# The query projection of attention as Strassen products, its mixed rows made beside the memory's values

## The chip, the cores and the metric

The kernel runs on one core of one Trainium2 chip. The metric is the time of one launch on the device, in microseconds (us). The engines are named as in the profile: PE (TensorE) multiplies, PEld is its weight load, DVE is VectorE, ACT is ScalarE, POOL is GpSimd, SP is the sync engine, whose queue issues most DMA transfers.

## What is computed

One layer of a decoder trunk, for 512 prompt tokens and 64 sample tokens (8 sequences of 8), model width 1024, all in float32. The part around the change, for the prompt (the samples have cached keys and values):

```python
h  = layer_norm(DEEPNORM_ALPHA * x + mixed @ w_o, ln1_g, ln1_b)
mk, mv = split(mem_prompt @ w_mem_kv)                # 256 memory tokens
xq = (h @ w_xq).reshape(B, L, X_HEADS, X_HEAD_DIM)    # 1024 x 1024 weights
sc = einsum('blhd,bmhd->bhlm', xq, mk) * X_HEAD_DIM ** -0.5
pr = softmax(sc)
xo = einsum('blhm,bmhd->blhd', pr, mv) @ w_xo
h  = layer_norm(DEEPNORM_ALPHA * h + xo, ln2_g, ln2_b)
ff = square(relu(h @ w_ff1)) @ w_ff2
y  = layer_norm(DEEPNORM_ALPHA * h + ff, ln3_g, ln3_b)
```

## The kernel before

**Layout.** Activations lie transposed: 1024 channels are 8 rows of 128 partitions, each row 576 tokens long (512 of the prompt, 64 of the samples), in two halves of 288 (`HALVES`). Weights come in chunks of 128 output channels by 1024 inputs (512 KB). To keep float32 accuracy, each operand is split into a rounded part (`hi`) and the rest (`lo`), and each product is made of three matmuls: hi by hi, hi by lo, lo by hi.

**How a chunk is made ready.** SP loads it into `raw` (two places) or `raw_third` (a third one, used by chunks 58 to 69). ACT copies it, rounding, into `whi` (`split`, 128x1024). POOL subtracts that from the loaded values into `wlo` (`lo_parts` and the loops beside it, 128x1024). PE waits for `lo_ready`. The semaphores `hi_ready`, `lo_ready` and `gemm_done` count chunks. All engines work in the order of their programs: a wait holds back whatever is written behind it.

**The stage around the change.** Chunks 56 to 63 give the memory's keys `mk`, one chunk at a time (24 matmuls of 256 columns). Chunks 64 to 71 give its values `mv`, two chunks at a time and for each half `mb` of the memory's tokens (24 matmuls). ACT takes each result out of PSUM (the copy to `mk` or `mv`, which counts up `taken[mb]`, on which PE's next use of that bank waits), and splits a later chunk. Beside it runs the first layer norm: DVE normalizes a row `res[:, j]` in four operations with one operand in PSUM (L2557), ACT applies gain and bias (`first_affine`: once into `h1_hi`, L1754, and twice, by halves, into PSUM banks 1 and 3, L1758), and DVE subtracts: `h1_lo` = bank - `h1_hi` (`first_lo`, L2549, two operations). `first_affine(j)` stands in ACT's program between the copies and the splits; in the values' stage rows 4, 5 and 6, and 7 come after the first copy of the first, second and third pair of chunks.

**The projection.** Chunks 72 to 79 (`C_XQ`) are multiplied at full depth: 8 chunks, 8 rows, 2 halves, 3 matmuls, that is 384 matmuls of 288 columns. ACT scales the result into `aq`. Then come the scores of attention (`scores(0)`, L1268), exponentials and so on; `C_XO` = 80 is the output projection.

**Strassen products already there.** The feed-forward part uses the scheme for its second matrix: a pair of chunks is cut into four blocks of 128x512 (two chunks, two halves of the depth), sums and differences of blocks are made by DVE (`sum_for`), split by ACT (`block_hi`, L1923) and POOL (L772), and seven products of half depth (12 matmuls of 288 columns each) replace eight.

## Time and profile before

| | |
|---|---|
| median of 3 runs | 1134.2 us (1133.99 to 1138.19) |
| the profiled execution | 1134.09 us |
| its span, first to last instruction | 1132.3 us |
| PE busy | 1098.4 us, 97% |
| DVE, ACT, POOL busy | 666.8, 488.0, 490.7 us |
| granted TensorE clock, mean | 0.992 of full speed |

The profiled execution lasted 1.8 us longer than its span, and is within 0.1 us of the median. Times in rows count from the start of the span. A matmul's recorded duration is longer than the distance to the next one, since matmuls overlap; the same holds, by about 0.1 us, on ACT and DVE. In a row "x2" is two instructions in one piece, and brackets hold the idle time before it and what ended it.

### The profile page before, as it was taken

The page shows a single profiled execution, that of the slowest core. Times are in us where ns is not written, and L with a number is a line of the kernel's source. Part 1 is how long each engine was busy: PE and PEld are TensorE (multiplying, and loading weights), DVE is VectorE, ACT ScalarE, POOL GpSimd, SP SyncE. Part 2 cuts the span into 40 slices and gives each one's busy share as a digit, 9 for nine tenths or more (in the row PEclk, how much of TensorE's full clock was granted, in tenths as well). Part 3 has the DMA queues.
Part 4 walks back from the last instruction along what each step waited for, and adds up shares of the span by engine and source line. Part 5 has one row for each costly group of instructions (what it writes and reads, how often), then busy time and mean ns, then how long its engine had stood idle before and what let it go on. Part 6 is the DMA issues. An engine that isn't in the chain of part 4 may idle for free.

```text
span 1132.3 us, 22856 instructions
## 1 busy us (share of the span) xinstructions
PE 1098.4 (97%) x9498; PEld 1049.9 (93%) x9498; DVE 666.8 (59%) x1190; ACT 488.0 (43%) x939; POOL 490.7 (43%) x306
## 2 busy tenths in 40 slices
PE   7999999999999999999999999997999999999995
PEld 7998878898899999999998689997999999999995
DVE  5888658774575525785202426758856856771137
ACT  6565315222234522236623425754356346435414
POOL 4433141011142434346642145635874784694503
PEclk9999999999999999999999999998999999999998
DMA  8224424001127322334455663212341251143102
GB/s 240 90 95 139 119 81 113 21 21 38 38 75 86 94 93 75 130 95 135 169 199 198 230 222 97 88 42 59 98 142 38 76 168 56 39 150 112 38 1 84
DMA packets 46868, 115.71 MB, mean 102 GB/s; under 512 B 15536, under 2 KB 18096, under 8 KB 46384
## 3 DMA queue, kind: packets, MB, share of 16 engines
q1 hardware_dynamic: 40880, 109.10, 30.4%
q10 hardware_dynamic: 5888, 5.18, 2.4%
q8 instruction: 75, 1.23, 0.5%
q14 instruction: 25, 0.20, 0.1%
HBM read 103.26 MB, written 7.53 MB: 98 GB/s over the span
## 4 chain that ended last, share of the span: by engine, by line
PE 86%; DVE 5%; ACT 5%; DMA 1%; issue 1%; SPq 1%; POOL 1%; ACTq 0%; DVEq 0%; POOLq 0%
PE bank L797 40%; PE bank L1430 14%; PE bank L1415 12%; PE bank L1384 5%; PE bank L1108 3%; PE bank L818 1%; PE bank L880 1%; PE bank L1298 1%; PE bank L1286 1%; SPq L630 1%; PE bank L1268 1%; ACT w_hi L1479 1%; DMA w_raw<-w 1%; ACT bank L1758 1%; PE bank L1051 1%
## 5 line engine op out<-in xcount | busy, mean ns | idle before, releaser
L731 POOL TENSOR_TENSOR w_lo<-w_raw,w_hi 128x1024 fp32r<-128x1024 f32 x68 | 168.2, 2475 | 346.5 <-ACT w_hi L1479 346.5
L797 PE MATMUL bank<-x_hi,w_hi 128*128 128x288 f32 x608 | 184.4, 303 | 0.0
L797 PE MATMUL bank<-x_lo,w_hi 128*128 128x288 f32 x608 | 179.6, 295 | 0.0
L797 PE MATMUL bank<-x_hi,w_lo 128*128 128x288 f32 x608 | 179.1, 295 | 0.0
L772 POOL TENSOR_TENSOR ff_lo_more<-ff_raw,ff_hi_more 128x512 fp32r<-128x512 f32 x91 | 128.5, 1436 | 66.8 <-ACT ff_hi_more L1923 66.8
L1479 ACT ACTIVATE w_hi<-w_raw 128x1024 fp32r<-128x1024 f32 x84 | 89.2, 1061 | 96.3 <-PE bank L797 63.2
L797 PEld LDWEIGHTS bank<-x_hi,w_hi 128*128 128x128 f32 x608 | 114.1, 188 | 5.8 <-issue 4.3
L797 PEld LDWEIGHTS bank<-x_hi,w_lo 128*128 128x128 f32 x608 | 114.5, 188 | 0.0
L797 PEld LDWEIGHTS bank<-x_lo,w_hi 128*128 128x128 f32 x608 | 114.3, 188 | 0.0
L772 POOL TENSOR_TENSOR ff_lo<-ff_raw,ff_hi 128x512 fp32r<-128x512 f32 x55 | 78.8, 1453 | 55.7 <-ACT ff_hi L1923 55.7
L1923 ACT ACTIVATE ff_hi_more<-ff_raw 128x512 fp32r<-128x512 f32 x91 | 53.7, 621 | 58.8 <-DMA ff_raw<-w 17.2
L2081 DVE SCALAR_TENSOR_TENSOR cv<-u,par,cv 128x512 f32<-128x512 f32 x120 | 62.4, 590 | 0.1
L2094 DVE SCALAR_TENSOR_TENSOR qkv<-qraw,par,qkv 128x512 f32<-128x512 f32 x36 | 44.9, 1247 | 10.5 <-ACT qkv L1512 10.5
L2568 DVE TENSOR_REDUCE sm<-bank 128x2 f32<-128x512 f32 x8 | 5.2, 686 | 66.4 <-PE bank L1268 66.4
L1923 ACT ACTIVATE ff_hi<-ff_raw 128x512 fp32r<-128x512 f32 x55 | 32.4, 621 | 24.2 <-DVE ff_raw L2746 5.7
L747 POOL TENSOR_TENSOR w_lo<-w_raw,w_hi 128x1024 fp32r<-128x1024 f32 x12 | 30.7, 2559 | 25.6 <-ACT w_hi L1479 25.6
L797 PE MATMUL bank<-z_hi,w_hi 128*128 128x288 f32 x128 | 37.9, 296 | 0.0
L797 PE MATMUL bank<-mixed_hi,w_hi 128*128 128x288 f32 x128 | 37.9, 296 | 0.0
L797 PE MATMUL bank<-h_hi,w_hi 128*128 128x288 f32 x128 | 37.9, 296 | 0.0
L797 PE MATMUL bank<-z_lo,w_hi 128*128 128x288 f32 x128 | 37.8, 295 | 0.0
L797 PE MATMUL bank<-mixed_lo,w_hi 128*128 128x288 f32 x128 | 37.8, 295 | 0.0
L797 PE MATMUL bank<-h_lo,w_hi 128*128 128x288 f32 x128 | 37.8, 295 | 0.0
(501 smaller groups left out, 3552.1 us busy)
## 6 DMA issues: line engine op xcount, KB each, us to landing
w_raw<-w SPq DMA_DIRECT2D x92, 512.0 KB, 3.6
ff_raw<-w SPq DMA_DIRECT2D x56, 512.0 KB, 3.7
kv<-kT SPq DMA_DIRECT2D x16, 512.0 KB, 7.6
kv<-v SPq DMA_DIRECT2D x16, 512.0 KB, 7.7
u<-u SPq DMA_DIRECT2D x32, 105.5 KB, 2.2
xraw<-xT SPq DMA_DIRECT2D x4, 576.0 KB, 7.6
sst<-sdelta SPq DMA_DIRECT2D x4, 512.0 KB, 5.9
sdelta_out<-sst ACTq DMA_DIRECT2D x4, 512.0 KB, 3.1
```

The lines of the kernel that those rows point to most:

```text
L731: nc.gpsimd.tensor_tensor(wlo[:, s], raw[:, s % RAW], whi[:, s].bitcast(f32), sub)\
L747: nc.gpsimd.tensor_tensor(w_lo(slot_of(c)), raw_of(c), w_hi(slot_of(c)).bitcast(f32), sub).then_inc(lo_ready, 1)
L772: nc.gpsimd.tensor_tensor(ff_w(b)[1], ff_from(b)[0], ff_w(b)[0].bitcast(f32), sub).then_inc(lo_ready, 1)
L797: ins = nc.tensor.matmul(bank[:, 0:b - a], lhsT=w[:, kb], rhs=cols_of(m, kb, a, b), start=(opens and i == 0 and j == 0), stop=(closes and ...
L1108: ins = T.matmul(bank[out, o:o + BLK], lhsT=a(r, hh, c), rhs=b(r, hh, c), start=True, stop=True)
L1384: ins = nc.tensor.matmul(bank[:, 0:c - a], lhsT=w[:, kb % 4], rhs=x_[:, kb, a:c], start=(opens and kb == first and j == 0), stop=(closes a ...
L1415: ins = nc.tensor.matmul(ff_bank(b), lhsT=w[:, i], rhs=x_, start=(i == j == 0), stop=(i == KB // 2 - 1 and j == 2))
L1430: ins = nc.tensor.matmul(ff_bank(b + p), lhsT=w[:, i], rhs=h2[part][p][:, 4 * h + i], start=(h == i == j == 0), stop=(h == 1 and i == 3 an ...
L1479: A_(w_hi(slot_of(c)), raw_of(c), ACT.Copy).then_inc(hi_ready, 1)
L1923: A_(ff_w(b)[0], src, ACT.Copy).then_inc(hi_ready, 1)
L2081: ins = V.scalar_tensor_tensor(dst, src(k), w, dst, mul, add)
L2094: V.scalar_tensor_tensor(qkv[:, j, PT], qraw[:, j, k:k + SEQ], pc("w_short", j * SHORT_K + k), qkv[:, j, PT], mul, add).then_inc(S("q_conv ...
```

## The change

The query projection becomes 28 Strassen products (4 pairs of chunks m and m+4, seven products k in the order `TURN` = 1, 5, 2, 6, 3, 7, 4), each of 12 matmuls of 288 columns. PE's new `q_product` takes the place of the two loops over `gemm`.

- **Rows.** `first_affine` now writes the affine row into `h1_hi` and, in place, into `res`. `first_lo` reads `res` in the place of the PSUM banks, and then mixes rows in place: one subtraction for j under 4, three for j of 4 and more. ACT rounds the mixed rows (`q_row_hi`: t1 to t4, 4 each), DVE makes their rests (`q_row_lo`).
- **Blocks.** The 28 blocks of 128x512 are made from pairs of chunks in `q_raw` (new, two chunks) and `raw`, in a ring of nine, seven ahead. DVE makes four sums a pair (`q_sum`), ACT rounds 28 blocks (`q_block_hi`), POOL makes 28 rests.
- **Results.** ACT copies product 1, DVE adds the others up into `aq` (`q_unit`, seven operations a pair, each with one operand in PSUM).
- **Order on ACT.** In the values' stage, the splits of chunks 72 to 75 are gone; t1 rows, t2 rows and the first five blocks stand between the copies of `mv`.
- **Loads and the chunks behind.** SP's loads of the pairs stand between those of the cached keys; the splits of chunks 80 to 83 move behind the products, two of them into attention.

The core of the diff:

```diff
+Q_BLOCKS, Q_RING, Q_AHEAD = 7 * PAIRS, 9, 7
...
+        def q_pair(m):
+            for e in range(2):
+                if m == 0:
+                    sp.wait_ge(lo_ready, chunk_count(TURNS3[-1]))
+                elif m == 1:
+                    sp.wait_ge(lo_ready, chunk_count(C_XQ - RAW + e))
+                else:
+                    sp.wait_ge(*q_lo(m - 2, 4 if e else 7))
...
-        lo_parts(C_XQ, C_XO + RING)
+        for b in range(Q_BLOCKS):
+            pool.wait_ge(hi_ready, C_XQ + b + 1)
+            nc.gpsimd.tensor_tensor(q_w(b)[1], q_from(b // 7, TURN[b % 7])[0], q_w(b)[0].bitcast(f32), sub).then_inc(lo_ready, 1)
...
+        def q_product(m, k):
+
+            b = q_block(m, k)
+            if b >= 8:
+                pe.wait_ge(*q_freed(b - 8))
+            elif b in (0, 2):
+                pe.wait_ge(taken[b // 2], (O_MEM + 2 * KB) // 2)
+            pe.wait_ge(*q_lo(m, k))
...
+        pe.wait_ge(*taken_at("c12", "q", PAIRS - 1))
...
             A_(h1[0][:, j], r, ACT.Identity, bias=pc("b1", j), scale=pc("g1", j))
-            if j:
-                act.wait_ge(*ln_step("ln1", "out", KB, WHOLE[0], j))
-            for h, half in enumerate(HALVES):
-                ins = A_(ps[1 + 2 * h][:, 0:HALF], res[:, j, half], ACT.Identity, bias=pc("b1", j), scale=pc("g1", j))
-            ins.then_inc(S("ln_aff"), 2)
+            A_(r, r, ACT.Identity, bias=pc("b1", j), scale=pc("g1", j)).then_inc(S("ln_aff"), 2)
...
+                    if i == 4:
+                        for t in range(PAIRS):
+                            q_row_hi("t1", t)
+                        for t in range(PAIRS - 1):
+                            q_row_hi("t2", t)
+                        q_block_hi(0)
+                    if i == 6:
+                        q_block_hi(3)
+                        q_block_hi(4)
...
+            if i == 4:
+                q_row_hi("t2", PAIRS - 1)
+                q_block_hi(1)
+                q_block_hi(2)
...
+        act.wait_ge(gemm_done, C_XQ)
+        for i in range(PAIRS):
+            q_row_hi("t3", i)
+        q_block_hi(5)
+        for i in range(PAIRS):
+            q_row_hi("t4", i)
+        q_block_hi(6)
...
             dve.wait_ge(*ln_step("ln1", "aff", KB, WHOLE[0], j + 1))
-            for h, half in enumerate(HALVES):
-                V.tensor_tensor(h1[1][:, j, half], ps[1 + 2 * h][:, 0:HALF], h1[0][:, j, half].bitcast(f32), sub)\
-                    .then_inc(S("ln_out"), 1)
+            for half in HALVES:
+                V.tensor_tensor(h1[1][:, j, half], res[:, j, half], h1[0][:, j, half].bitcast(f32), sub).then_inc(S("ln_out"), 1)
+            i = j % PAIRS
+            r11, r12, r21, r22 = (q_row(which, i) for which in ("11", "12", "21", "22"))
+            if j < PAIRS:
+                V.tensor_tensor(r11, r12, r11, sub).then_inc(S("hid_new"), 1)
+            else:
+                V.tensor_tensor(r12, r22, r12, sub).then_inc(S("hid_new"), 1)
+                V.tensor_tensor(r22, r22, r11, sub).then_inc(S("hid_new"), 1)
+                dve.wait_ge(*new_at("t2", "q", i))
+                V.tensor_tensor(r21, r21, r22, sub).then_inc(S("hid_new"), 1)
...
+        def q_sum(m, k):
+
+            a11, a12, a21, a22 = q_half(m, 0, 0), q_half(m, 0, 1), q_half(m, 1, 0), q_half(m, 1, 1)
+            if k == 5:
+                dve.wait_ge(*q_loaded(m, 1))
+                ins = V.tensor_tensor(a21, a21, a22, add)
+            else:
+                dve.wait_ge(*q_lo(m, {6: 1, 3: 5, 7: 6}[k]))
...
+        for t, sum_next in (("t1", (0, 5)), ("t2", (0, 6)), ("t3", (0, 3)), ("t4", (0, 7))):
+            q_sum(*sum_next)
+            for i in range(PAIRS):
+                q_row_lo(t, i)
```

What stands on the engines, as the two programs are built. DVE, in the values' stage, around the rests of row 4 (`h_lo` is `h1_lo`, `bank` is PSUM, `res` is in SBUF). Before:

```order
L2557 TENSOR_TENSOR res<-res,bank 128x288 x2
L2557 TENSOR_TENSOR res<-res,bank 128x288 [waits ln_norm] x2
L2549 TENSOR_TENSOR h_lo<-bank,h_hi 128x288 [waits ln_aff]
L2549 TENSOR_TENSOR h_lo<-bank,h_hi 128x288
```

Now:

```order
L2704 TENSOR_TENSOR res<-res,bank 128x288 x2
L2704 TENSOR_TENSOR res<-res,bank 128x288 [waits ln_norm] x2
L2688 TENSOR_TENSOR h_lo<-res,h_hi 128x288 [waits ln_aff]
L2688 TENSOR_TENSOR h_lo<-res,h_hi 128x288
L2694 TENSOR_TENSOR res<-res 128x288
L2695 TENSOR_TENSOR res<-res 128x288
L2697 TENSOR_TENSOR res<-res 128x288 [waits hid_new]
```

The two subtractions lost their operand in PSUM, and three more with both operands in SBUF stand between them and the next row's normalization.

ACT, from the third pair of the values' chunks to the end of that stage. Before:

```order
L1781 ACTIVATE mv<-bank 128x256 [waits gemm_done]
L1754 ACTIVATE h_hi<-res,par 128x576 [waits ln_norm]
L1758 ACTIVATE bank<-res,par 128x288 [waits ln_out]
L1758 ACTIVATE bank<-res,par 128x288
L1479 ACTIVATE w_hi<-w_raw 128x1024 [waits raw_loaded0,gemm_done]
L1781 ACTIVATE mv<-bank 128x256
L1479 ACTIVATE w_hi<-w_raw 128x1024 [waits raw_loaded1]
L1781 ACTIVATE mv<-bank 128x256 [waits gemm_done]
L1479 ACTIVATE w_hi<-w_raw 128x1024 [waits raw_loaded0,gemm_done]
L1781 ACTIVATE mv<-bank 128x256
```

Now:

```order
L1896 ACTIVATE mv<-bank 128x256 [waits gemm_done]
L1858 ACTIVATE h_hi<-res,par 128x576 [waits ln_norm]
L1859 ACTIVATE res<-res,par 128x576
L1877 ACTIVATE q_rows<-res 128x288 [waits hid_new] x7
L1888 ACTIVATE q_first_block<-q_raw 128x512 [waits raw_loaded2]
L1896 ACTIVATE mv<-bank 128x256 [waits gemm_done]
L1877 ACTIVATE q_rows<-res 128x288 [waits hid_new]
L1888 ACTIVATE w_hi<-q_raw 128x512 [waits gemm_done,sums]
L1888 ACTIVATE w_hi<-q_raw 128x512 [waits gemm_done,raw_loaded2]
L1896 ACTIVATE mv<-bank 128x256 [waits gemm_done]
L1888 ACTIVATE w_hi<-q_raw 128x512 [waits gemm_done,sums] x2
L1896 ACTIVATE mv<-bank 128x256 [waits gemm_done]
```

The last two copies to `mv`, which free banks 0 and 2 for PE, now stand behind rows and blocks that wait for DVE (`hid_new`, `sums`).

## Rows read from the trace of the kernel before

**Rows 1.** The page: busy us, share and instructions of each engine.

```profile
PE 1098.4 (97%) x9498; PEld 1049.9 (93%) x9498; DVE 666.8 (59%) x1190; ACT 488.0 (43%) x939; POOL 490.7 (43%) x306
```

**Rows 2.** Chain that ended last, 500 to 625 us: start, us, what.

```profile
546.61 0.99 ACT w_hi L1479
...
550.02 2.42 POOL w_lo L747
...
552.48 6.02 PE bank L1242 x48
558.51 51.11 PE bank L797 x384
```

**Rows 3.** The same chain over the whole span, feed-forward part.

```profile
872.62 44.63 PE bank L1415 x336
917.24 50.98 PE bank L1430 x384
```

**Rows 4.** Timeline of DVE: start, us, line, operation, out<-in, forms.

```profile
462.50 0.76 DVE L2519 SCALAR_TENSOR_TENSOR res<-x_lo,res 128x576 f32<-128x576 f32 x1
463.30 2.84 DVE L2499 TENSOR_TENSOR lns<-lns,res 128x576 f32<-128x576 f32 x1
```

**Rows 5.** Timeline of POOL at the same moment.

```profile
462.64 2.88 POOL L731 TENSOR_TENSOR w_lo<-w_raw,w_hi 128x1024 fp32r<-128x1024 f32 x1 [4.00 <-ACT w_hi L1479]
```

**Rows 6.** Single lines: ns min/median/max of one, first and last start.

```profile
L2549 DVE TENSOR_TENSOR h_lo<-bank,h_hi x16: 445/449/460, 529.3 to 552.0; 128x288 fp32r<-128x288 f32 x16
...
L2784 DVE TENSOR_TENSOR fresh<-fresh x12: 447/1543/1552, 749.8 to 971.2; 128x288 f32<-128x288 f32 x12
...
L747 POOL TENSOR_TENSOR w_lo<-w_raw,w_hi x12: 2351/2414/2887, 488.2 to 550.0; 128x1024 fp32r<-128x1024 f32 x12
...
L772 POOL TENSOR_TENSOR ff_lo_more<-ff_raw,ff_hi_more x91: 1268/1406/1786, 772.1 to 1070.4; 128x512 fp32r<-128x512 f32 x91
...
L1923 ACT ACTIVATE ff_hi_more<-ff_raw x91: 613/617/637, 771.4 to 1067.5; 128x512 fp32r<-128x512 f32 x91
```

**Rows 7.** Timeline of ACT in the memory's stage.

```profile
529.49 1.05 ACT L1479 ACTIVATE w_hi<-w_raw 128x1024 fp32r<-128x1024 f32 x1
530.44 0.85 ACT L1754 ACTIVATE h_hi<-res,par 128x576 fp32r<-128x576 f32 x1
531.19 1.10 ACT L1758 ACTIVATE bank<-res,par 128x288 f32<-128x288 f32 x2
...
538.25 0.37 ACT L1781 ACTIVATE mv<-bank 128x256 f32<-128x256 f32 x1
```

**Rows 8.** Timeline of POOL in the memory's stage (chunks 65, 68 and 69).

```profile
530.61 2.42 POOL L747 TENSOR_TENSOR w_lo<-w_raw,w_hi 128x1024 fp32r<-128x1024 f32 x1 [2.13 <-ACT w_hi L1479]
...
541.45 2.41 POOL L747 TENSOR_TENSOR w_lo<-w_raw,w_hi 128x1024 fp32r<-128x1024 f32 x1 [2.39 <-ACT w_hi L1479]
543.81 2.38 POOL L747 TENSOR_TENSOR w_lo<-w_raw_third,w_hi 128x1024 fp32r<-128x1024 f32 x1
```

**Rows 9.** Timeline of DVE: two rows normalized, one row, two rests in SBUF.

```profile
525.83 3.01 DVE L2557 TENSOR_TENSOR res<-res,bank 128x288 f32<-128x288 f32 x8
...
530.05 1.54 DVE L2557 TENSOR_TENSOR res<-res,bank 128x288 f32<-128x288 f32 x4
...
751.51 0.82 DVE L2765 TENSOR_TENSOR hid_t_lo<-fresh,hid_t_hi 128x288 fp32r<-128x288 f32 x2
```

**Rows 10.** Waits from 740 to 780 us: us in total, times, longest.

```profile
PE bank L1415 <- DVE hid_lo L2765: 7.2, 1, 7.2
```

**Rows 11.** Stages: us, busy (x) of PE, PEld, DVE, ACT, POOL, clock, DMA, GB/s.

```profile
770.00:777.20 7.20, 0.00 (x0) 0.00 (x0) 6.17 (x9) 3.27 (x8) 4.14 (x3) 0.63 0.38 100
777.20:781.00 3.80, 3.80 (x16) 3.80 (x17) 3.30 (x9) 2.44 (x6) 0.57 (x1) 0.50 0.22 87
```

**Rows 12.** Timeline of ACT in attention, third head.

```profile
632.19 0.47 ACT L1809 ACTIVATE att_p<-bank,sm 128x256 f32<-128x256 f32 x1 [3.79 <-DVE sm L2577]
```

**Rows 13.** Timeline of DVE in attention, third head.

```profile
634.36 1.22 DVE L2583 TENSOR_TENSOR att_p<-att_p,sm 128x1024 f32<-128x1024 f32 x1
```

More of the change, by code:

```diff
@@ L674, in _, with late_weights @@
             sp.dma_start(raw_of(c), A["w"][c]).then_inc(raw_loaded[raw_at(c)[0]], 16)
-        weights(C_XQ, C_XQ + 4)
+        def q_pair(m):
[6 more added lines that the diff above has]
+                    sp.wait_ge(*q_lo(m - 2, 4 if e else 7))
+                dst, sem = (raw[:, e], raw_loaded[e]) if m % 2 else (q_raw[:, e], raw_loaded[RAW])
+                sp.dma_start(dst, A["w"][C_XQ + m + PAIRS * e]).then_inc(sem, 16)
+        def late_weights(first, last):
+            for c in range(first, last):
+                sp.wait_ge(lo_ready, chunk_count(c) - RAW)
+                sp.dma_start(raw[:, c % RAW], A["w"][stored_at(c)]).then_inc(raw_loaded[c % RAW], 16)
+        q_pair(0)
+        q_pair(1)
         sp.wait_ge(*ln("ln1", "res", KB, KB))
@@ L683, in _ @@
                         .then_inc(S(f"kv_loaded{pair}"), 16)
-                    if r == pair == 0 and i in (0, 2):
-                        weights(C_XQ + 4 + 2 * i, C_XQ + 8 + 2 * i)
-        weights(C_XO + 4, C_FF)
-        for c in range(C_FF, LATE):
-            sp.wait_ge(lo_ready, c - RAW + 1)
-            sp.dma_start(raw[:, c % RAW], A["w"][stored_at(c)]).then_inc(raw_loaded[c % RAW], 16)
+                if r == 0:
+                    q_pair(2 + pair)
+            if r == 0:
+                late_weights(C_XO, C_XO + RING)
+        late_weights(C_XO + RING, LATE)
         for r in range(2 * PAIRS * (QUARTERS - 1) + PAIRS):
@@ L756, in h2_lo @@
             nc.gpsimd.tensor_tensor(h2[1][i][:, j], res[:, j, HALVES[i]], h2[0][i][:, j].bitcast(f32), sub).then_inc(S("ln_out"), 1)
-        pool.wait_ge(gemm_done, C_XO)
+        for c in range(C_XO, C_XO + RING):
+            lo_part(c)
+        pool.wait_ge(*q_done(PAIRS - 1, TURN[-1]))
         pool.wait_ge(S("att_p"), X_HEADS)
@@ L1774, in _, with q_row_hi, q_block_hi @@
                 first_affine(i - 4)
+        def q_row_hi(t, i):
+            act.wait_ge(*new_at(t, "q", i))
+            A_(q_part(t, i)[0], q_row(Q_ROW[t], i), ACT.Copy).then_inc(S("hid_hi"), 1)
+        def q_block_hi(b):
+            m, k = b // 7, TURN[b % 7]
+            src, ready = q_from(m, k)
+            act.wait_ge(*ready)
+            if b >= Q_RING:
+                act.wait_ge(gemm_done, C_XQ + b - Q_RING + 1)
+            elif b:
+                act.wait_ge(gemm_done, C_XQ - (2 if b <= RING else 0))
+            A_(q_w(b)[0], src, ACT.Copy).then_inc(hi_ready, 1)
         for i in range(0, KB, 2):
@@ L1845, in _ @@
         flipped(1)
+        for s in range(2, RING):
+            act.wait_ge(gemm_done, C_XQ + Q_BLOCKS - 7 + 2 * s)
+            split(C_XO + s)
         exps(2)
@@ new lines, in q_unit, with scaled, done @@
+        def q_unit(m):
+            r11, u, v = row_of_step(m, "11"), row_of_step(m, "21"), row_of_step(m, "22")
+            def scaled(out, k, old):
+                dve.wait_ge(*q_done(m, k))
+                V.scalar_tensor_tensor(out, ps[q_block(m, k) % 8][:, 0:HALF], X_DIM ** -0.5, old, mul, add)\
+                    .then_inc(S("banks_taken"), 1)
+            def done(name):
+                dve.wait_ge(*taken_at(name, "q", m))
+            dve.wait_ge(*hi_at("p1", "q", m))
+            q_sums_ahead(q_block(m, 1))
+            q_sums_ahead(q_block(m, 5))
+            scaled(aq[:, m, T1], 2, r11)
+            q_sums_ahead(q_block(m, 2))
+            scaled(u, 6, r11)
+            done("u")
+            scaled(v, 5, u)
+            q_sums_ahead(q_block(m, 6))
+            done("v")
+            scaled(aq[:, m, T2], 3, v)
+            q_sums_ahead(q_block(m, 3))
+            scaled(aq[:, m + PAIRS, T2], 7, v)
+            scaled(u, 7, u)
+            q_sums_ahead(q_block(m, 7))
+            done("u7")
+            scaled(aq[:, m + PAIRS, T1], 4, u)
+            q_sums_ahead(q_block(m, 4))
@@ L2564, in _ @@
+        T1, T2 = HALVES
+        dve.wait_ge(*lo_at("t4", "q", PAIRS - 1))
+        for m in range(PAIRS):
+            q_unit(m)
         ch = own
```

139 lines of the change are left out of this document (104 added, 35 removed).

## The prediction

> **What bounds the kernel now.** The page comes first: PE is busy 97% of the span [rows 1], so the time is PE's work plus its few gaps. The chain that ended last shows the stretch of the change: the last pair of the memory's values at 552.48, then the projection, 384 matmuls in 51.11 us, 133 ns each, ending at 609.62 [rows 2]. What releases the values' last pair is POOL's rest of chunk 71, that waits for the rest of chunk 70, that waits for ACT's split at 546.61 [rows 2]. So ahead of the projection PE is not the bound: ACT, with POOL behind it, is. Then I read the timelines of ACT, POOL and DVE there, since the change adds work to all three.
>
> **The gain.** 28 products of 12 matmuls are 336 in the place of 384. The same scheme in the feed-forward part takes 44.63 us for 336, beside 50.98 for 384 [rows 3]. The term is 51.1 - 44.6 = -6.5 us, if PE never waits in it.
>
> **What two operands in SBUF cost on DVE.** Before, the rests of a row read PSUM: 16 of them, 445 to 460 ns, none slower, though POOL works beside them (L2549) [rows 6]. With both operands in SBUF it is otherwise. At 462.50 such an operation runs; POOL starts at 462.64 and is recorded 2.88 us where it needs 2.35 at the least; DVE's next, at 463.30, takes 2.84 us where 0.76 is its own, and ends 0.6 us after POOL's end at 465.52 [rows 4 to 6]. So one engine waits for the other's whole instruction, and between two of DVE's in a row POOL gets its turn. For 288 columns the same shows as 447 ns or 1543 ns beside a 128x512 of POOL (L2784) [rows 6]. The Trainium skill, in "SBUF — State Buffer", section "Who interferes with whom", states the same against this change: a DVE instruction with two SBUF inputs contends with a GpSimd instruction that reads SBUF, and the second one blocks fully. By the page and by the rows the walk below comes out alike; without such waiting it comes out as the second rival.
>
> The change puts 16 rests and 16 mixes with both operands in SBUF into the memory's stage, then 16 rests of mixed rows and 4 sums before the first unit is fed. I walk the stage with these distances from start to start: DVE 0.37 us for 288 columns, 1.5 for a row normalized [rows 9], some 0.6 for 128x512; ACT 0.76 for an affine of 576, so 1.5 for both where it was 0.76 + 1.1, 0.95 for a split, 0.3 for a copy to `mv` [rows 7], 0.37 for a row (taken like DVE's), 0.53 for a block of 0.62 (L1923) [rows 6]; POOL 2.35 for a chunk, 1.28 for a block [rows 6].
>
> **The memory's stage.** Up to row 0 nothing moves. POOL's rest of chunk 65 runs from 530.35 to 532.7. DVE's rests of row 1 are ready at 531.8: the first waits to 532.7, the second ends at 533.4, POOL takes chunk 66 (asked for at 533.1) to 535.8, the mix of row 1 ends at 536.2 and row 3 is normalized at 537.7. ACT, which would have reached the affine of row 3 at 535.7, starts it at 537.7. After rests and mix of row 2, row 4 is ready at 541.2; the affine of row 4 stands before the split of chunk 68, so that is done at 543.8 where before POOL could start on it at 541.45 [rows 8]. DVE's five operations of row 4 now meet POOL's chunks 68 and 69 in turn: one before, one between, three behind, with 68 ending at 546.5 and 69 at 549.2 (before 546.2, 543.81 + 2.38 [rows 8]). Row 6 is normalized at 551.9 only, its affine ends at 553.5, the split of chunk 70 follows at 553.5 (before 546.6 [rows 2]), and the rest of chunk 71 ends at 559.7 (before 552.4 [rows 2]). PE's last pair runs from 559.7 to 565.5, against 558.5. **Term: +7.0 us.** The bounds: without waits on DVE, the shorter affines bring the end to 557.0 (-1.5 us); with one more POOL instruction of 2.4 us before row 6, +9.4. I take +7.0, since each of its waits is one of the kind of rows 4.
>
> **The first unit.** Product 1's bank is freed by the copy to `mv` behind blocks 1 and 2 on ACT. Block 1 needs the first sum, and DVE reaches it at 564.5, after the mixes of row 7. Blocks to 566.3, copy to 566.6: product 1 starts at 566.7, 1.2 us after the values. Products 1 and 5 run to 569.9. The third, k = 2, needs bank 2, whose copy stands behind block 4 on ACT, that behind the sum for k = 3 on DVE, that behind the rests of t1 and t2, which take turns with POOL's blocks 1, 2 and 3 of 1.28 us. I get the sum at 573.1, the block at 573.7, the copy at 574.0: PE waits 4.2 us. Behind it, t3 and t4 rows and their blocks are late by 0.4 and 1.1 us, and the second unit's block for k = 5 by 0.7. **Terms: +1.2, +4.2, +2.2.** Bounds: nothing, and twice this. The one like event in the trace is the start of the feed-forward's products, where PE stood 7.2 us for the rest of a mixed row [rows 10], between my sum of 7.6 and nothing, near the sum.
>
> The clock matters here little. In that gap of 7.2 us the granted clock fell, and the first 3.8 us behind it ran at 0.50, the 1.2 GHz level, 16 matmuls at 0.24 us [rows 11]. If it falls in my gap of 4.2 us, some 15 matmuls cost 0.1 us more each, 1.5 us, but the waits behind it shrink by as much; I count 0, and 2 in the range. The Trainium skill, in "TensorE: Matmul & The Clock Gate", on the warmup, also has the clock halved by idleness; the rows bear that out, and whether 4.2 us is enough no row shows.
>
> **The units behind.** POOL needs 7 blocks of some 1.45 us a unit, 10.2 of 11.15; DVE's seven additions have an operand in PSUM. In the feed-forward part the same load did not stop PE [rows 3]. Nothing is added.
>
> **The end and attention.** Scores wait for the addition of product 3, two products before the last, and the last addition, one of 288 columns, runs while PE multiplies the scores: nothing. Two splits of chunks 82 and 83 (1.9 us) fall into ACT's wait of 3.79 us before the third head's exponentials [rows 12], and POOL's 4.7 us behind them end about when DVE starts on that head at 634.36 [rows 13]; 0, at most 1. SP has the loads of pairs 2 and 3 behind waits for POOL's blocks, and behind them chunks 80 to 83 and the next cached keys and values, which wait for the scores anyway; all come in time by my walk.
>
> **Sum.** -6.5 + 7.0 + 1.2 + 4.2 + 2.2 = +8.1, and 0.2 for the odd ends between instructions: +8.3. The profiled execution of 1134.1 us becomes 1142.4; it equals the median of 1134.2 within 0.1.
>
> **The rivals.** First, the values' stage holds, and only the start of the products costs: if DVE's operations slip between POOL's, or ACT's slack of some us takes up the delay, then -6.5 and the 7.2 us of rows 10 give 1134.8. For it: before, POOL waited 2.39 us for ACT ahead of chunk 68 alone [rows 8], so it has gaps to slip into. Against it: POOL's chunks follow one another just where row 4's five operations fall. Second, not slower but clearly faster: operations with both operands in SBUF hardly meet POOL; this decides as soon as the copy behind block 4 is done by 560. Then the values end at 557.0, the products follow without a gap, -1.5 - 6.5: 1126.1, or 1127.6 without the shorter affines. Against it: rows 4 and 6. Third, slower still: POOL's blocks, each held up by a sum, take 1.79 us, their longest [rows 6], and with nine places PE falls behind them: 28 x 1.79 = 50.1 in the place of 44.6, +5.5, less what the first unit's waits cover: 1147.
>
> **Chances.** The forecast 0.50 (1138 to 1146 by its bounds of some 4 us on either side), the first rival 0.22 (1132 to 1138), the second 0.18, the third 0.10. What a measurement can tell from no change is 0.5%, 5.7 us. Faster by more than that, under 1128.5: the second rival and a bit of the first, 0.20. Slower, over 1139.9: most of the forecast and the third, 0.54. Within: 0.26. The range from 1127.5 to 1147 leaves out most of the second rival and half of the third.
>
> **What would show it.** Right: rests of rows (the new `h_lo<-res,h_hi`) with durations up to 2.8 us, PE idle before pairs three and four of the values, the values ending near 565, a gap of some 4 us before the third product, then some 33.5 us (three quarters of 44.6) for the last 21 products. Wrong in the first step: the values ending by 559, the rests at 0.45 us. Wrong in the second: the first unit of 84 matmuls in 11.2 us. Wrong in the third: gaps of PE in units two to four.

## The result, and the profile after

The changed kernel takes 1140.9 us (median of 8 runs, 1140.07 to 1142.6) where the kernel before takes 1134.5 beside it (8 runs): a ratio of 1.0047, 95% interval 1.0035 to 1.0059. The prediction was 1142.4, slower, in a range from 1127.5 to 1147. The profiled execution has a span of 1138.9 us, where before had 1132.3, +6.6.

The page, part 1, of the changed kernel answers to [rows 1]:

```profile
PE 1097.6 (96%) x9450; PEld 1046.4 (92%) x9450; DVE 731.9 (64%) x1266; ACT 495.6 (44%) x955; POOL 514.1 (45%) x326
```

To split the 6.6 us I use three marks, which I read in every run below: DVE's first normalization of row 0 (the stage's start), PE's first matmul of the projection, and PE's first matmul of the scores. Before they stand at 525.83 [rows 9], 558.34 and 609.46 us; after at 527.23, 564.68 and 616.08.

| | stage's start | start to projection | projection to scores | scores to end |
|---|---|---|---|---|
| before | 525.8 | 32.5 | 51.1 | 522.8 |
| after | 527.2 | 37.5 | 51.4 | 522.8 |

So 1.4 us of the 6.6 lie ahead of the stage, 4.9 between its start and the projection, and 0.3 in the projection itself, which has 48 matmuls fewer. From the scores on nothing differs. The 1.4 us are not the change's. Stage rows of 150 to 160 us (busy us and count of PE, PEld, DVE, ACT, POOL; then clock, DMA share, GB/s), first of before, then of after:

```profile
150.00:160.00 10.00, 9.63 (x122) 6.71 (x126) 4.67 (x15) 1.03 (x2) 3.78 (x2) 1.00 0.05 19
```

```profile
150.00:160.00 10.00, 9.73 (x99) 5.85 (x98) 4.29 (x14) 0.64 (x2) 3.78 (x2) 0.83 0.01 2
```

There the code is the same, yet the clock was 0.83 and 99 matmuls are recorded where 122 were. In other executions below it is 0.66 (the stage then starts at 529.0 to 530.3 us, in a version of the kernel before too), 0.83 again (527.1) or 1.00 (525.5 to 526.4). It differs from one profiled execution to the next, so I compare stages from their own start.

In the memory's stage it is DVE that the reader has to watch. Its timeline after (start, us, line, out<-in; in brackets the wait ahead):

```profile
533.21 1.64 DVE L2688 TENSOR_TENSOR h_lo<-res,h_hi 128x288 fp32r<-128x288 f32 x2
534.77 2.67 DVE L2692 TENSOR_TENSOR res<-res 128x288 f32<-128x288 f32 x1
537.36 1.53 DVE L2704 TENSOR_TENSOR res<-res,bank 128x288 f32<-128x288 f32 x4
...
546.30 2.54 DVE L2697 TENSOR_TENSOR res<-res 128x288 f32<-128x288 f32 x1
548.76 1.53 DVE L2704 TENSOR_TENSOR res<-res,bank 128x288 f32<-128x288 f32 x4
```

And POOL's at the same time:

```profile
534.47 2.65 POOL L828 TENSOR_TENSOR w_lo<-w_raw_third,w_hi 128x1024 fp32r<-128x1024 f32 x1 [0.31 <-ACT w_hi L1583]
537.21 2.50 POOL L828 TENSOR_TENSOR w_lo<-w_raw,w_hi 128x1024 fp32r<-128x1024 f32 x1
544.91 3.61 POOL L828 TENSOR_TENSOR w_lo<-w_raw,w_hi 128x1024 fp32r<-128x1024 f32 x1 [5.20 <-ACT w_hi L1583]
```

The mix at 534.77 starts 0.3 us behind POOL's rest of a chunk, takes 2.67 us and ends 0.3 us behind POOL's end at 537.12. The mix at 546.30 takes 2.54 us where the same line takes 0.46 without POOL, and there POOL too is longer: 3.61 us for 2.4, for it had waited for DVE's operations first: four of them ran through from 544.71 to 546.26 us while it stood. The normalization of row 6 begins at 548.76 only, and ACT hands the delay on (ACT's timeline):

```profile
538.93 0.87 ACT L1858 ACTIVATE h_hi<-res,par 128x576 fp32r<-128x576 f32 x1 [1.80 <-DVE res L2704]
542.26 0.87 ACT L1858 ACTIVATE h_hi<-res,par 128x576 fp32r<-128x576 f32 x1 [1.43 <-DVE res L2704]
...
550.33 0.87 ACT L1858 ACTIVATE h_hi<-res,par 128x576 fp32r<-128x576 f32 x1 [2.50 <-DVE res L2704]
551.10 0.85 ACT L1859 ACTIVATE res<-res,par 128x576 f32<-128x576 f32 x1
551.87 1.04 ACT L1583 ACTIVATE w_hi<-w_raw 128x1024 fp32r<-128x1024 f32 x1
```

The split at 551.87 stood at 546.61 before [rows 2]; 1.4 of the 5.3 us are the later start. PE's waits in and behind the stage (its timeline, lines with a wait of 0.2 us or more):

```profile
540.97 0.36 PE L1327 MATMUL bank<-w_hi,mem_hi 128*128 128x256 f32 x1 [0.64 <-ACT mv L1896]
545.15 0.39 PE L1327 MATMUL bank<-w_hi,mem_hi 128*128 128x256 f32 x1 [1.07 <-ACT mv L1896]
551.11 0.39 PE L1327 MATMUL bank<-w_hi,mem_hi 128*128 128x256 f32 x1 [2.81 <-POOL w_lo L828]
564.68 0.40 PE L1346 MATMUL bank<-h_hi,q_first_block 128*128 128x288 f32 x1 [0.31 <-ACT mv L1896]
571.55 0.40 PE L1346 MATMUL bank<-h_hi,w_hi 128*128 128x288 f32 x1 [3.44 <-ACT mv L1896]
583.13 0.50 PE L1346 MATMUL bank<-q_rows,w_hi 128*128 128x288 f32 x2 [0.22 <-POOL w_lo L831]
```

The 3.44 us ahead of the third product are the wait for the copy that frees bank 2; ACT has it behind block 4, which waits for a sum of DVE:

```profile
570.60 0.63 ACT L1888 ACTIVATE w_hi<-q_raw 128x512 fp32r<-128x512 f32 x1 [2.51 <-DVE q_raw L2722]
571.14 0.37 ACT L1896 ACTIVATE mv<-bank 128x256 f32<-128x256 f32 x1
```

And behind both long waits the clock fell (stage rows as above; the second and the last row show parts of the stretches above them at 0.50, the level of 1.2 GHz):

```profile
551.00:556.00 5.00, 4.89 (x28) 4.90 (x29) 4.97 (x11) 3.66 (x7) 3.06 (x3) 0.66 0.68 236
553.00:555.50 2.50, 2.50 (x14) 2.50 (x13) 2.50 (x5) 1.16 (x3) 2.50 (x2) 0.50 0.84 341
...
571.50:576.00 4.50, 4.45 (x24) 4.45 (x25) 2.91 (x6) 2.80 (x9) 1.74 (x2) 0.68 0.12 51
573.50:576.00 2.50, 2.50 (x13) 2.50 (x12) 1.47 (x4) 1.34 (x4) 0.64 (x1) 0.50 0.22 92
```

So the 4.9 us of the memory's stage are two things. PE's waits are 4.83 us (0.64, 1.07, 2.81 and 0.31) where before had 1.35 (1.12 and 0.23): 3.5 us. The other 1.4 us are matmuls at the low clock behind the wait of 2.81 us, which stand 0.21 us apart in the place of 0.12. Most of these 1.4 us cost nothing of their own: POOL's rest of chunk 71 ended at 557.96 only, and the last pair of the values started at 558.45, so that without the fall of the clock PE would have waited there for all but 0.45 us of them.

### The profile page after: what moved, and what is told of

Its sections match the earlier page's. It is cut to its first block, busy times and chain, and to the rows that moved or that the text cites. A ratio compares the mean times of both kernels' runs of the same rounds, so it can differ in the third digit from the quotient of the medians.

```text
span 1138.9 us, 22883 instructions
## 1 busy us (share of the span) xinstructions
PE 1097.6 (96%) x9450; PEld 1046.4 (92%) x9450; DVE 731.9 (64%) x1266; ACT 495.6 (44%) x955; POOL 514.1 (45%) x326
## 4 chain that ended last, share of the span: by engine, by line
PE 42%; DVE 4%; POOL 2%; ACT 2%; issue 0%; DMA 0%; ACTq 0%; DVEq 0%
PE bank L1534 13%; PE bank L1519 10%; PE bank L882 8%; PE bank L1488 5%; PE bank L1346 2%; PE bank L1401 1%; PE bank L1389 1%; PE bank L1371 1%; POOL w_lo_more L835 0%; POOL ff_lo_more L857 0%; POOL ff_lo L857 0%; POOL w_lo L831 0%; PE bank L931 0%; DVE ff_raw L2963 0%; ACT att_p L1945 0%
## 5 line engine op out<-in xcount | busy, mean ns | idle before, releaser
L812 POOL TENSOR_TENSOR w_lo<-w_raw,w_hi 128x1024 fp32r<-128x1024 f32 x56 | 140.0, 2502 | 312.9 <-ACT w_hi L1583 312.9
L1583 ACT ACTIVATE w_hi<-w_raw 128x1024 fp32r<-128x1024 f32 x76 | 80.5, 1061 | 83.3 <-PE bank L882 63.2
L828 POOL TENSOR_TENSOR w_lo<-w_raw,w_hi 128x1024 fp32r<-128x1024 f32 x12 | 32.1, 2682 | 28.1 <-ACT w_hi L1583 28.0
L882 PE MATMUL bank<-z_hi,w_lo 128*128 128x288 f32 x128 | 37.6, 294 | 0.0
L882 PE MATMUL bank<-mixed_hi,w_lo 128*128 128x288 f32 x128 | 37.6, 294 | 0.0
L2129 ACT ACTIVATE fresh<-bank 128x288 f32<-128x288 f32 x48 | 17.1, 409 | 46.5 <-PE bank L1534 46.5
```

Of the source, the lines that this page charges most:

```text
L812: nc.gpsimd.tensor_tensor(wlo[:, s], raw[:, s % RAW], whi[:, s].bitcast(f32), sub)\
L828: nc.gpsimd.tensor_tensor(w_lo(slot_of(c)), raw_of(c), w_hi(slot_of(c)).bitcast(f32), sub).then_inc(lo_ready, 1)
L882: ins = nc.tensor.matmul(bank[:, 0:b - a], lhsT=w[:, kb], rhs=cols_of(m, kb, a, b), start=(opens and i == 0 and j == 0), stop=(closes and ...
L1583: A_(w_hi(slot_of(c)), raw_of(c), ACT.Copy).then_inc(hi_ready, 1)
```

## The experiments

Theory A: an operation of DVE with both operands in SBUF and an instruction of POOL wait for one another, whole instructions long; ACT, DVE and POOL each work in order, so the delay runs on from one to the next until PE. The rivals: the delay is the added work or the dependences themselves (theory B), or the place of single copies in ACT's order (theory C). Each run's time stands beside runs of the kernel before on the same chip. The medians of before were 1135.0, 1135.0, 1135.1 and 1135.0 us for the four groups of runs. The changed kernel itself was timed only beside the 1134.5 above, so a distance from its 1140.9 us goes across groups. Line numbers in the diffs are left out.

**One operand in PSUM.** The rests and mixes of the stage read a bank in the place of the row; what it holds is not the row, so the kernel leaves the true rests and mixes out.

```
-  V.tensor_tensor(h1[1][:, j, half], res[:, j, half], h1[0][:, j, half].bitcast(f32), sub)
+  V.tensor_tensor(h1[1][:, j, half], ps[1 + 2 * h][:, 0:HALF], h1[0][:, j, half].bitcast(f32), sub)
...
-  V.tensor_tensor(r11, r12, r11, sub)
+  V.tensor_tensor(r11, bank, r11, sub)
```

> The changed kernel, but the 16 rests of rows and the 16 mixes of the memory's stage read one operand from PSUM bank 1 or 3 (old contents, so rests and mixed rows are other numbers); count, size and order of the operations are unchanged. Theory A (an operation with two SBUF operands waits for POOL's whole instruction): none of the 32 takes over 0.5 us, the memory's values end 4 to 6 us earlier than in the changed kernel, the third product hardly waits, 1129 to 1133 us. Rival B (the delay is DVE's and ACT's added work itself): the values end within 1 us of the changed kernel's, 1139 to 1141 us.

Measured: 1133.1 us, ratio 0.9981 (0.9966 to 0.9997), 7.8 us under the changed kernel, as theory A has it. PE's waits in the values' stage are 0.26 and 0.17 us; ahead of the third product 1.90 stay.

**The kernel before with the same operands.** Affine in place, rests from `res`, no mixes, 384 matmuls.

```
-  for h, half in enumerate(HALVES):
-      ins = A_(ps[1 + 2 * h][:, 0:HALF], res[:, j, half], ACT.Identity, bias=pc("b1", j), scale=pc("g1", j))
+  A_(r, r, ACT.Identity, bias=pc("b1", j), scale=pc("g1", j)).then_inc(S("ln_aff"), 2)
...
-  V.tensor_tensor(h1[1][:, j, half], ps[1 + 2 * h][:, 0:HALF], h1[0][:, j, half].bitcast(f32), sub)
+  V.tensor_tensor(h1[1][:, j, half], res[:, j, half], h1[0][:, j, half].bitcast(f32), sub)
```

> The kernel before with one part of the change: the affine row goes into res in place, and the 16 rests read it from there in the place of PSUM; no Strassen. Theory A: rests with durations up to 2.8 us, the shorter affines (0.3 us a row) are given back, 1133 to 1137 us. Rival B: rests stay at 0.45 us and ACT's shorter affines show, 1132 to 1133 us.

Measured: 1134.6 us, 1.0002 (0.9986 to 1.0017). Groups of DVE by shape, 526 to 558 us (busy us, mean ns of one; idle time ahead), first of before, then of this run:

```profile
L2549 DVE TENSOR_TENSOR h_lo<-bank,h_hi 128x288 fp32r<-128x288 f32 x16 | 6.6, 452 | 8.4 <-ACT bank L1758 8.4
```

```profile
L2545 DVE TENSOR_TENSOR h_lo<-res,h_hi 128x288 fp32r<-128x288 f32 x16 | 15.0, 984 | 1.9 <-ACT res L1755 1.9
```

The waiting is there, 16 x (984 - 452) = 8.5 us of it, and costs little: DVE had 8.4 us of idle time to put it in. By the trace the stage is 0.9 us longer than before (33.4 for 32.5; PE waits 1.18 and 1.52 us where it waited 1.12 and 0.23), which the median doesn't show. That it is the mixes on top, 16 operations more, that use this cover up, is the reading that fits; no run has the mixes without the products behind them.

**Norms first.** DVE normalizes all eight rows, then makes rests and mixes.

```
+  dve.wait_ge(*new_at("t1", "q", i))
...
+  LEAD = 8
-  for j in range(KB):
-      for i, op in enumerate((sub, mul)):
+  for j in range(KB + LEAD):
+      for i, op in enumerate((sub, mul)) if j < KB else ():
...
-      if j:
-          first_lo(j - 1)
-  first_lo(KB - 1)
+      if j >= LEAD:
+          first_lo(j - LEAD)
```

> The changed kernel with DVE normalizing all eight rows before the first rest and mix. Theory A: rests and mixes still wait for POOL, but no affine of ACT, and so no split, waits for them: PE's values end at most 1 us later than in the kernel before, 1131 to 1136 us. Rival B (ACT's own added work delays the values): they end as in the changed kernel, 1139 to 1141 us.

Measured: 1139.1 us, 1.0040 (1.0024 to 1.0056): A's time was missed. Its mechanism was there, PE's waits for POOL's chunks went down to 0.57 and 0.26 us, but two others stood behind them (PE's timeline):

```profile
551.78 0.39 PE L1327 MATMUL bank<-w_hi,mem_hi 128*128 128x256 f32 x1 [0.26 <-POOL w_lo L828]
558.40 0.58 PE L1327 MATMUL bank<-w_hi,mem_hi 128*128 128x256 f32 x1 [3.49 <-ACT mv L1896]
569.63 0.61 PE L1346 MATMUL bank<-h_hi,w_hi 128*128 128x288 f32 x1 [3.47 <-ACT mv L1896]
```

The first is new: ACT's copy of a bank stands behind three t2 rows, each of which waits 1.3 to 1.5 us for a mix. I had followed the splits and not the copies.

**The copy ahead.** ACT makes blocks 3 and 4 behind the two last copies to `mv`.

```
-                    if i == 6:
-                        q_block_hi(3)
-                        q_block_hi(4)
...
+        q_block_hi(3)
+        q_block_hi(4)
```

> The changed kernel with the last copy of the memory's values ahead of blocks 3 and 4 on ACT. The wait of 3.4 us before the third product goes in either theory. Theory A (behind it stands the chain of sums, blocks and row rests on DVE, ACT and POOL, that ends at the 13th product): the gap moves to products four to seven and the time falls by under 1.5 us, 1139.5 to 1141 us. Rival C (the copy is what costs): 3.4 us and the clock's 1.6 us come back, 1136 to 1137.5 us.

Measured: 1139.4 us, 1.0040 (1.0025 to 1.0056), hardly under the changed kernel, whose stages it has to 0.1 us: theory A, 0.1 us under its range, and C is out. The wait of 3.44 us became two:

```profile
571.00 0.40 PE L1346 MATMUL bank<-h_hi,w_hi 128*128 128x288 f32 x1 [1.06 <-POOL w_lo L831]
575.03 0.85 PE L1346 MATMUL bank<-q_rows,w_hi 128*128 128x288 f32 x2 [2.17 <-POOL w_lo L831]
```

The copy was only the last link: the sums and blocks behind it are late by themselves.

**Copies and rows early.** On ACT, behind the memory's last product: copies, t3 rows, block 3, t4 rows, blocks 4 to 6.

```
-        q_block_hi(5)
+        q_block_hi(3)
         for i in range(PAIRS):
             q_row_hi("t4", i)
+        q_block_hi(4)
+        q_block_hi(5)
```

> ScalarE's order alone: behind the memory's last product come the copies of its two banks, then the four t3 rows, block 3, the four t4 rows, blocks 4, 5, 6 (changed kernel: blocks 3 and 4, copies, t3 rows, block 5, t4 rows, block 6). The run with the copies alone moved ahead turned the third product's 3.4 us of waiting for the copy into 1.1 and 2.2 us of waiting for GpSimd's rests of blocks, whose source is a weight sum that stands on VectorE behind rests which wait for ScalarE's rows. Theory A (one chain through ScalarE, VectorE and GpSimd, each in its own order): rows earlier bring the sums and blocks 3 to 6 forward, the gaps between 568 and 580 us fall from 3.4 to under 1.5 in all, TensorE's clock keeps its level there, 1137 to 1139 us. Theory B (the sums are late because of VectorE's own rests and mixes, not because of ScalarE's order): the gaps stay at 3 us or more, 1139.5 to 1141.

Measured: 1140.4 us, 1.0037 (1.0024 to 1.0049). By the median B, but the gaps between A's and B's: 1.28 and 1.29 us, 2.6 together. Projection to scores is 49.3 us for 51.4. The median shows half a microsecond of these 2 and the ratio 1.1 us (1.0037 for 1.0047, of 1135); with an interval of 1.4 us to either side the run can't say how much of them reaches the time.

**Banks, with right values.** ACT writes the affine to banks 1 and 3 as before, for rows 0 to 3 the second half to an SBUF tile too, and waits for DVE's last mix of the row ahead.

```
+  act.wait_ge(*new_at("t1" if j <= PAIRS else "t4", "q", (j - 1) % PAIRS))
...
+  A_(ps[1 + 2 * h][:, 0:HALF], res[:, j, half], ACT.Identity, bias=pc("b1", j), scale=pc("g1", j))
...
-  V.tensor_tensor(r12, r22, r12, sub)
-  V.tensor_tensor(r22, r22, r11, sub)
+  V.tensor_tensor(r12, b3, fresh[:, 1, i], sub)
+  V.tensor_tensor(r22, b3, r11, sub)
```

> The whole computation, right in every value, with the first run's cure: ScalarE writes the affine to PSUM banks 1 and 3, as in the kernel before, and for rows 0 to 3 the second half to an SBUF tile too; every rest and every mix of VectorE then reads one operand from PSUM and one from SBUF. Price: ScalarE has 4 more operations of about 0.5 us, and from row 1 on waits for VectorE's last mix of the row ahead. Theory A (VectorE's operations with both operands in SBUF wait for GpSimd's whole instruction): as in the first run the long rests (2.5 to 5 us) go, the values' stage has gaps under 1 us in all, 1133 to 1136 us. Theory B (the first run gained because its mixes no longer waited for ScalarE's in-place affine or for one another, a dependence, not a lock): the dependences are all back here, so 1139 to 1141.

Measured: 1138.1 us, 1.0023 (1.0011 to 1.0036), between the two forecasts: 2.8 us under the changed kernel. DVE's long operations are gone, but ACT, with more to do and a wait for DVE in each row, now splits late: PE waits 1.41 and 1.44 us for POOL's rests that stand behind such splits.

**Banks, copies and rows early**, the edits of the two runs above together.

> The kernel with one operand from PSUM and ScalarE's order with copies and rows early, together; values all right. Theory A: the values' stage as with the banks alone, and the third product's gap (1.9 us in the first run) goes too, since the rows are free as soon as the memory's product is done: 1130 to 1133.5 us, under the kernel before (1134.5). Theory B (the two cures take away the same wait): no better than the banks alone, within 0.7 us of it.

Measured: 1134.0 us, 0.9990 (0.9980 to 1.0000). Far from B's 1138.1, half a microsecond over A's range. Groups of DVE, 526 to 562 us, of this run:

```profile
L2697 DVE TENSOR_TENSOR h_lo<-bank,h_hi 128x288 fp32r<-128x288 f32 x16 | 6.6, 452 | 6.3 <-ACT fresh L1864 3.7 <-ACT bank L1867 2.5
```

The rests are back at 452 ns. Of all versions of the changed kernel with right values this is the best, 6.9 us under it, and level with the kernel before.

**Norms first, copies ahead of t2 rows too**, operands in SBUF: the edits of the third run and of "copies and rows early", and besides:

```
-                        for t in range(PAIRS - 1):
-                            q_row_hi("t2", t)
                         q_block_hi(0)
...
-                q_row_hi("t2", PAIRS - 1)
+                for t in range(PAIRS):
+                    q_row_hi("t2", t)
```

> Norms ahead of all rests and mixes on VectorE (as in the third run), copies and rows early on ScalarE behind the memory's product, and in the values' third pair ScalarE's copy of the second bank ahead of the four t2 rows, block 0 kept ahead of it. All operands stay in SBUF. The third run had lost what it won to one wait of 3.5 us: that copy stood behind t2 rows that wait for VectorE's mixes. Theory A (the delay is a chain through in-order queues, and moves to the next item that stands behind it): the 3.5 us go, and the third product's 3.5 us shrink; what stays is VectorE's own delay by GpSimd at the first products, 1134 to 1137. Theory B (VectorE's delay of some 10 us is fixed, and first products wait for its rests in any order): 1138 to 1140.

Measured: 1137.4 us, 1.0020 (1.0007 to 1.0034), 0.4 over A's range. The wait of 3.49 us went and a longer one came for the next copy behind the same t2 rows:

```profile
562.21 0.61 PE L1346 MATMUL bank<-h_hi,q_first_block 128*128 128x288 f32 x1 [4.95 <-ACT mv L1896]
```

**Splits first, with banks.** As the last version with banks; besides, ACT makes the affines of rows 4 and 6 behind the splits of their pair, and the third pair's second copy ahead of the t2 rows.

```
-                    for j in ((4,), (5, 6), (7,), ())[i // 2]:
+                    for j in ((), (5,), (7,), ())[i // 2]:
...
                 split(c + RING + 1)
+                first_affine(4 + i)
```

> Values all right. The run with banks and early rows, and two more changes of ScalarE's order in the values' stage: the affines of rows 4 and 6 behind the two weight splits of their pair instead of ahead, and the copy of the third pair's second bank ahead of the t2 rows (block 0 kept ahead of it). In the run with banks and early rows TensorE waited 1.42 and 1.43 us for GpSimd's rest of the third and fourth pair's first chunk, since ScalarE had split it at 543.3 and 550.8 us, 2.1 and 3 us after TensorE was through with the slot, behind those affines (the second behind a wait of 1.32 us for VectorE). Theory A (in that run ScalarE's order is what is left of the loss): both gaps go, the rows are late by 2 us at no cost, 2.9 us less than that run's 1134.0: 1130 to 1132.5. Theory B (the affines are now late for VectorE, and the first products wait for their rests or for t2's rows instead): 1133.5 to 1135.

Measured: 1135.0 us, 1.0001 (0.9988 to 1.0013): theory B. One of the two waits went, the other is 1.15 us, since the affine of row 5 now waits for DVE ahead of the second pair's splits, and 2.6 us came back at the third product and the one behind it, whose sums stand behind the rests and mixes of row 7.

**Splits first, operands in SBUF**, and **the same with one operand in PSUM**. These two differ in the operand of the 32 rests and mixes that lies in PSUM in the second, and in nothing else (the first experiment's edit; as there, what the bank holds is not the row). Counts, order and semaphores are the same. They ran on two chips, each beside the kernel before (1135.1 and 1135.0 us).

> The same orders on ScalarE (splits ahead of the affines of rows 4 and 6, copies, rows and block 0 early) with all operands of the rests and mixes in SBUF, as in the changed kernel: it differs from the run just above in the banks alone. Theory A (VectorE's long operations bind: some 10 us lost to GpSimd's instructions between the first rest and the first product): the values' stage loses its gaps, but the first or third product waits 3 us or more for what VectorE makes late, 1135.5 to 1139. Theory B (ScalarE's order was the whole loss, and the long operations are covered): 1130 to 1133, no more than 1 us above the run just above.

> As the run with the splits ahead of the affines and all operands in SBUF (1139.4 us), but the 16 rests of rows and the 16 mixes read their first operand from PSUM banks 1 and 3, whose content is not the row: the values of the rests and mixes are left wrong, the number, size and order of all instructions and all waits are the same. It differs from that run in where the first operand lies, and in nothing else. Theory A (an operation of VectorE with both operands in SBUF waits out GpSimd's instruction; that is what the changed kernel loses in the memory's stage): no gap over 1 us for TensorE up to the first product, the first product 5 us or more earlier against the stage's start, 1129 to 1132.5, below the kernel before. Theory B (the waits of TensorE come from ScalarE's order and from the number of its instructions, whatever VectorE does): 1137 or more.

Measured: 1139.4 us, 1.0049 (1.0034 to 1.0064), and 1133.2 us, 0.9976 (0.9960 to 0.9991): 6.2 us for the place of one operand by the medians, 8.3 by the two ratios, and 8.6 by the stages below. By their times both are A, 0.4 and 0.7 us over its ranges; B is excluded by 6.4 us or more in the one and 3.8 in the other. In the second A's mechanism holds as well (no gap over 0.24 us before the first product). In the first the loss came elsewhere than A had put it: the values' stage didn't lose its gaps, and neither the first nor the third product waited. PE waits 3.64 us for ACT's copy ahead of the values' last product, since the copy stands behind the affine of row 7, which waits 5.04 us for a row that DVE normalizes late (PE's timeline, then ACT's):

```profile
550.39 0.38 PE L1327 MATMUL bank<-w_hi,mem_hi 128*128 128x256 f32 x1 [1.89 <-ACT mv L1896]
561.91 0.58 PE L1327 MATMUL bank<-w_hi,mem_hi 128*128 128x256 f32 x1 [3.64 <-ACT mv L1896]
```

```profile
558.11 0.87 ACT L1858 ACTIVATE h_hi<-res,par 128x576 fp32r<-128x576 f32 x1 [5.04 <-DVE res L2703]
```

DVE by groups, 527 to 564 us, in SBUF:

```profile
L2687 DVE TENSOR_TENSOR h_lo<-res,h_hi 128x288 fp32r<-128x288 f32 x16 | 16.1, 1044 | 0.3 <-ACT res L1859 0.2
L2703 DVE TENSOR_TENSOR res<-res,bank 128x288 f32<-128x288 f32 x29 | 11.1, 444 | 0.0
L2691 DVE TENSOR_TENSOR res<-res 128x288 f32<-128x288 f32 x4 | 4.0, 1001 | 0.0
```

and with one operand in PSUM:

```profile
L2704 DVE TENSOR_TENSOR res<-res,bank 128x288 f32<-128x288 f32 x32 | 12.2, 447 | 0.0
L2687 DVE TENSOR_TENSOR h_lo<-bank,h_hi 128x288 fp32r<-128x288 f32 x16 | 6.6, 452 | 3.4 <-ACT res L1859 3.1
L2692 DVE TENSOR_TENSOR res<-bank,res 128x288 f32<-128x288 f32 x4 | 1.8, 448 | 0.0
```

16 x (1044 - 452) + 4 x (1001 - 448) are 11.7 us of waiting on DVE; from the stage's start to the projection the two traces differ by 41.5 - 30.8 = 10.7. The normalizations, which read a bank, take 444 and 447 ns.

**The kernel before, splits first.** The affines of rows 4 and 6 behind the splits of their pair, in the kernel before.

> The kernel before with the affines of rows 4 and 6 behind the splits of their pair, nothing else: what the same reordering is worth where there are no mixes, so that the changed kernel's best version is held against a before that has it too. The profile of before shows waits of 1.12 and 0.23 us for GpSimd's rests at the third and fourth pair. If both go: 1133 to 1134 (1.3 us under before); if the affines' delay costs the first product as much, or VectorE's rests run into the same GpSimd instructions later: 1134.3 to 1135.5.

Measured: 1134.05 us, 0.9988 (0.9975 to 1.0000): as expected. PE waits nowhere between 526 and 622 us, and the 1.3 us of waits are what the time fell by (1.1).

All stages side by side, from the traces (us), beside the median:

| | start to projection | projection to scores | sum | median | ratio to before |
|---|---|---|---|---|---|
| before | 32.5 | 51.1 | 83.6 | 1134.5 | |
| changed | 37.5 | 51.4 | 88.8 | 1140.9 | 1.0047 |
| one operand in PSUM | 31.2 | 49.9 | 81.1 | 1133.1 | 0.9981 |
| before, operands in SBUF | 33.4 | 51.1 | 84.5 | 1134.6 | 1.0002 |
| norms first | 36.7 | 51.6 | 88.2 | 1139.1 | 1.0040 |
| copy ahead | 37.4 | 51.4 | 88.8 | 1139.4 | 1.0040 |
| copies and rows early | 37.4 | 49.3 | 86.8 | 1140.4 | 1.0037 |
| banks | 36.2 | 49.4 | 85.6 | 1138.1 | 1.0023 |
| banks, copies and rows early | 36.2 | 47.4 | 83.5 | 1134.0 | 0.9990 |
| norms first, copies ahead | 36.7 | 49.3 | 86.0 | 1137.4 | 1.0020 |
| banks, splits first | 34.5 | 49.3 | 83.8 | 1135.0 | 1.0001 |
| splits first | 41.5 | 47.4 | 88.8 | 1139.4 | 1.0049 |
| one operand, splits first | 30.8 | 49.3 | 80.2 | 1133.2 | 0.9976 |
| before, splits first | 31.2 | 51.1 | 82.3 | 1134.05 | 0.9988 |

The medians are the coarser measure here. The five profiled executions with a clock of 0.66 at 150 to 160 us (one operand in PSUM; copies and rows early; banks; banks, splits first; before, splits first) took 0.6 to 3.1 us longer than their kernel's median, the six experiments with 1.00 were within 1.0 us of it. So a median depends on how many of its executions fell there, long before the change. As distances from before, of 1135 us, ratios and stages agree within 1.1 us in every row, medians and stages within 2.2.

## Why the prediction was right, and where its terms were off

**Two operands in SBUF: right.** In the changed kernel the 16 rests take 785 ns in the mean, the mixes of three of the four lines 723 to 1004, where 448 to 459 are their own. The Trainium skill says in "SBUF — State Buffer", section "Who interferes with whom", that a VectorE instruction with two SBUF inputs contends with a GpSimd instruction that reads SBUF; the trace agrees (2.67 us beside POOL's 2.65, 0.45 without), and the pair of kernels with one difference prices it at 6.2 us of time, 8.6 by the stages. This is the step that the sign of the forecast hung on, and the second rival (1126.1), which denied it, is out: with one operand in PSUM the time is 1133.1, not even then 1126.

**The memory's stage: right in kind, too large.** The terms +7.0 and +1.2 say that the projection starts 8.2 us late; it was 4.9. The step that failed is that of row 4: I let its five operations meet POOL's chunks 68 and 69 in turn, two waits, and had row 6 normalized at 551.9. In the trace the first four slipped through while POOL itself waited (its 3.61 us), one mix waited 2.54 us, and row 6 was normalized by 550.3, which is 548.9 on the base of before. Of my signs, PE idle before pairs three and four of the values, only the first came: 2.81 us, and none before the fourth. The splits came 3.0 us earlier than in my walk (550.5 for 553.5 on that base), and all behind them too. The first product's own wait was 0.31 us for 1.2. POOL's instruction had started 0.2 us behind the first of DVE's five and got its turn only behind the fourth, where DVE itself stood 0.1 us for a semaphore. What decides whose turn it is no run varied, so a walk gives the kind of the waits here, not their number.

**The third product: right.** +4.2 predicted, 3.44 measured, by the very chain named: copy, block 4, sum. The run with the copy moved shows that it was not the copy: the chain behind it is as late.

**The waits behind it: too large.** 2.2 predicted, 0.22 and 0.19 us measured. The blocks were ready, since PE was held up by other things.

**The clock: counted as nothing, and it cost some 1.6 us.** Projection to scores is 6.7 us over 336 x 0.133 = 44.7. Waits are 3.85 of this. The best version with banks has 1.2 us beside its waits (47.4 - 44.7 - 1.44), which leaves 2.85 - 1.2, about 1.6 us, for matmuls at the low clock behind the third product's wait. The step that failed is "the waits behind it shrink by as much": those waits were 0.41 us and left nothing to shrink. The 2 us in the range were for this. In the memory's stage, where the prediction had no term for the clock, it fell too, at a cost of its own of some 0.45 us, as worked out above.

**The gain: true in count, not in full.** 192 matmuls at the end, in units with a single wait ahead of them, run in 26.32 us (chain that ended last, answering to [rows 2]):

```profile
589.92 26.32 PE bank L1346 x192
616.24 3.47 PE bank L1371 x16
```

That is 137 ns each where the old projection had 133, 0.8 us over these 192; the extra time is not spread but stands at the start of five of these 16 products, where the first two steps are up to 0.27 and 0.21 us. The other products run at 133 ns. Of what it is made no run tells. The -6.5 is in truth nearer -5.3.

**Units two to four, end and attention: right.** No wait of PE over 0.22 us from the second unit on in the changed kernel, and scores to end is 522.8 us in both. The last 21 products took 34.9 us (581.17 to 616.08) where I had 33.5. The third rival (POOL as the bound, 1147) is out.

From the projection on the terms -6.5, +4.2, +2.2 and +0.2 give +0.1, and 0.3 was measured: there a wait too large by 0.8 and one by 1.8 stood against the clock and the slower matmuls that I had left out. So the sum of the stages, +5.2 for +8.3, was missed by the memory's stage alone. The medians differ by 6.4 us, 1.2 more than the stages. The ratio of 1.0047, 5.3 us, agrees with the stages, so the 1.2 us are most likely the medians' own. They made the predicted time look better than its terms were: by the stages the change costs 5.2 us, not 8.3.

The first rival (1134.8, the values' stage holds) did not come. The version with banks and early copies comes near its time, 1134.0, but not in its way: there the values' stage doesn't hold (36.2 us for 32.5), and the products hardly wait.

## What to carry to other kernels

Moving element-wise work into a stretch where GpSimd works is not free because VectorE is idle there: let every VectorE operation beside GpSimd read one operand from PSUM, and count the idle time as the cover it is (here 8.4 us hid all but 0.9 of 8.5 us of waiting; with 16 operations more it was not enough). Where three engines work in order, one for another, follow not only the item that waits today but all that stand behind the late ones; with one order mended, the delay came out at the next copy or block. And 48 matmuls fewer, 6.5 us on paper, paid 0.9 us by the medians and 2.1 by the stages against a kernel before with its own waits mended (1133.2 and 80.2, with operands that are not the rows, for 1134.05 and 82.3), and right versions gained nothing that can be told from it.
